# The last h chunk of three feed-forward stages, turned by VectorE a token tile at a time

## The chip, the cores and the metric

One core of one Trainium2 chip runs the kernel as a single program. The metric is the device time of one execution in microseconds, lower is better. TensorE (PE in the profile) multiplies, VectorE (DVE) and ScalarE (ACT) prepare its operands and take its results, and SyncE (SP) starts most of the transfers.

## The reference

A trunk of two layers over 256 tokens of 1024 channels, all float32. Each layer is a feed-forward stage, a mixer and a second feed-forward stage:

```python
def swiglu(x, w_gate, w_up, w_down):
    return (jax.nn.silu(x @ w_gate) * (x @ w_up)) @ w_down
...
    for l in range(DEPTH):
        x = x + 0.5 * swiglu(rms_norm(x, ffn1_norm[l]), ffn1_gate[l], ffn1_up[l], ffn1_down[l])
        h = rms_norm(x, mix_norm[l])
...
        x = x + merged @ w_out[l]
        x = x + 0.5 * swiglu(rms_norm(x, ffn2_norm[l]), ffn2_gate[l], ffn2_up[l], ffn2_down[l])
    return rms_norm(x, final_norm)
```

The feed-forward width is 2816. The change touches only the end of three of the four feed-forward stages; the fourth, which ends the kernel, has its own tail and stays.

## The kernel before, in words

**Tiles and split products.** The 256 tokens are two token tiles of 128. Every float32 operand of a large product is split in a rounded part (hi) and the rest (lo), and TensorE makes three matmuls for one product (`mm3`, L1474 to L1476). Weights come from memory as a stream of "units" of 128x2048 floats into a ring of three buffers `raw`. For each unit ScalarE writes `whi` (L582, in two halves; L603 whole, inside the loop) and VectorE writes `wlo = raw - whi` (L968 in halves; L963 whole). SyncE reloads a buffer when both `hi_done` and `lo_done` have passed for the unit in it.

**A feed-forward stage.** It goes over 11 chunks of 256 of the 2816 columns. For chunk i TensorE makes gate and up products of token tile 0 into bank `G[0]` and of tile 1 into `G[1]` (`gate_up`, 24 matmuls each). ScalarE makes a tanh (L654) and VectorE makes h out of it in two instructions (`swiglu`, L1069 and L1070). h has tokens on partitions, but the down product needs it as stationary operand with its channels on partitions, so it has to be turned. In all chunks but the last VectorE turns both token tiles together with 16 transposes of 32x32 blocks (`turn_h`, L1081, result in `hT`); ScalarE rounds the result (`round_h`, L660) and VectorE makes the rest (`rest_of_h`, L1087). The names of the profile differ a little from the code: `h`, `tg` and `hT` are slices of the tile `shared_q`, `hThi` and `hTlo` of `ybhi` and `yblo`, and `T` and `O` are the banks of `TO`.

**The end of a stage.** `down(last)` adds the product of the chunk before the last one, and right behind it `down(FI)` the product of the last chunk. Both take token tile 0 (banks `SC`) and then tile 1 (banks `TO`), 12 matmuls a tile. The last chunk's h is turned by TensorE: between the two token tiles of `down(last)` stand four transposes of 128x128 into the bank `T[0]` (L1572). ScalarE rounds that bank whole and VectorE makes the rest of it whole.

**What follows in order on each engine.** Every engine has a fixed order of its own and waits on semaphores. Behind the last chunk VectorE has the split of the next stage's first unit (unit 33 counted from the stage's start), half of unit 34, then `x_update(0)` (L1108), which adds the down product of tile 0 to x, the other half of unit 34, `lift_first` (L992) and `x_update(1)`. TensorE makes the "lift" of the next stage, eight transposes of the new x of tile 0 (L1490), ahead of the last six matmuls of `down(FI)`, and waits there for `x_up`, which `x_update(0)` counts up:

```python
                def lift_between(tok, half):
                    if tok and half:
                        m, nxt = after(l, occ)
                        lift(m, nxt, 0, 0)
                        lift(m, nxt, 0, 1)
```

Of the kernel before, what the change touches and what calls it, by code (L numbers as in the profile page):

```python
# [31 lines left out]
P = 128  # L32
# [94 lines left out]
def trunk(nc, x_in, pos_in, stream, small_in, w1_in, const_in, final_in, out):  # L127
    ctx = ExitStack()
    with ctx:
# [121 lines left out]
        tanh_done = sem("tanh_done")  # L251
        h_done = sem("h_done")
        ht_filled = sem("ht_filled")
        ht_hi_done = sem("ht_hi_done")
        ht_lo_done = sem("ht_lo_done")
        acc_done = sem("acc_done")
# [322 lines left out]
        def _(act):  # L579
# [48 lines left out]
            def ffn(l, occ):  # L628
# [72 lines left out]
                if (l, occ) == (L - 1, 1):  # L701
                    for tok in range(TOKS):
                        sl = slice(tok * P, (tok + 1) * P)
                        act.wait_ge(last_turned, tok + 1)
                        act.activation(hThi[1][:, :, sl], last_turn[:, :, sl], ACT.Copy).then_inc(last_hi_done, 1)
                else:
                    split(l, at, 3 * last + 3)
                    round_h(o * FI + FI, 1, T[0][:, :])
                    m, which = after(l, occ)
                    split(l, at, FFN_UNITS + 1)  # L710
                    lift(m, which, 0)
                    square(lift_of(m, which), 0)
                    split(l, at, FFN_UNITS + 2)
                    square(lift_of(m, which), 1)
                    lift(m, which, 1)
# [233 lines left out]
        def _(dve):  # L949
# [75 lines left out]
            def ffn(l, occ):  # L1025
# [40 lines left out]
                def swiglu(g, tok, chain):  # L1066
# [4 lines left out]
                        h[:, tok, :], h[:, tok, :], rs_sq[:, tok : tok + 1], G[tok][:, FCH : 2 * FCH], ALU.mult, ALU.mult  # L1071
                    ).then_inc(h_done, 1)

                def turn_h(g):

                    dve.wait_ge(h_done, g * 2 + 2)
                    blocks = h.rearrange("p t (k c j) -> p t k c j", k=2, c=4)
                    turned = hT.rearrange("p k (t r i) -> p t k r i", t=TOKS, r=4)
                    for r in range(4):
                        for c in range(4):  # L1080
                            ins = dve.transpose(  # L1081
                                turned[32 * c : 32 * c + 32, :, :, r, :], blocks[32 * r : 32 * r + 32, :, :, c, :])
                    ins.then_inc(ht_filled, 1)
# [52 lines left out]
                steps.restart()  # L1136
                dve.wait_ge(ht_filled, o * FI + last)
                swiglu(o * FI + last, 0, steps.then)
                split(l, at, 3 * last + 2)
                if (l, occ) == (L - 1, 1):  # L1140
                    rest_of_tile(0)
                swiglu(o * FI + last, 1, steps.then)
                if (l, occ) == (L - 1, 1):
                    rest_of_tile(1)
                else:
                    split(l, at, 3 * last + 3)
                    rest_of_h(o * FI + FI, 1, T[0][:, :])
                    m, which = after(l, occ)
                    split(l, at, FFN_UNITS + 1, 0)
                    x_update(0)  # L1150
                    split(l, at, FFN_UNITS + 1, 1)
                    lift_first(m, which)
                    x_update(1)
                    split(l, at, FFN_UNITS + 2)
                    lift_second(m, which)
# [315 lines left out]
        def _(pe):  # L1471
# [42 lines left out]
            def ffn(l, occ):  # L1514
# [49 lines left out]

                    ins.then_inc(unit_used if tok else gu_filled, 1)

                def turn_h(n):

                    pe.wait_ge(h_done, n * 2)
                    for k in range(2):  # L1570
                        for tok in range(TOKS):
                            ins = pe.transpose(  # L1572
                                T[0][:, k * S + tok * P : k * S + (tok + 1) * P], h[:, tok, k * P : (k + 1) * P], ident)
                    ins.then_inc(ht_filled, 1)

                def down(n, base, u, first=False, between=None, turn=None):


                    s, j = u % RING, 1 if between else 0
                    pe.wait_ge(ht_lo_done, n)  # L1580
                    for tok in range(TOKS):
                        sl = slice(tok * P, (tok + 1) * P)
                        for half in range(2):
                            if between:
                                between(tok, half)
                            if turn is not None and tok and half == 0:
                                turn_h(turn)
                            for k in range(2):
                                if tok == 0 and half == 0:
                                    pe.wait_ge(lo_done, part_value(u, k, base))  # L1590
                                c = k * D + half * 512
                                ins = mm3(
                                    ACC[tok][half][:, :], hThi[j][:, k, sl], hTlo[j][:, k, sl], whi[s][:, c : c + 512],
                                    wlo[s][:, c : c + 512], first and k == 0, between is not None and k == 1,
                                )
# [59 lines left out]
                if (l, occ) == (L - 1, 1):  # L1655
                    last_downs()
                else:
                    down(o * FI + last, l * LAYER_UNITS, at + 3 * last + 1, turn=o * FI + FI)
                    down(o * FI + FI, l * LAYER_UNITS, at + 3 * last + 2, between=lift_between)

            def mixer(l):
# [401 lines left out]
```

## Time and profile before

| | before |
|---|---|
| median of 3 runs | 1185.83 us (1185.78 to 1185.97) |
| the profiled execution, its own time | 1186.04 us |
| its span from first to last instruction | 1184.3 us |
| PE busy | 1174.6 us, 99% |
| DVE busy | 971.7 us, 82% |
| ACT busy | 605.8 us, 51% |
| mean granted TensorE clock | 0.998 |

The profiled execution takes 1.7 us more than its span, for what lies around the first and the last instruction. Times in rows of a timeline are microseconds from the start of the span. A matmul's duration holds its way through the array, so successive matmuls overlap, and what one costs is the distance between two starts.

### The profile page before, as it was taken

What the parts mean: (1) busy time and instruction counts of PE and PEld (TensorE: products, weight loads), DVE (VectorE), ACT (ScalarE), POOL (GpSimd) and SP (SyncE); (2) the same over time, 40 slices, a digit from 0 to 9 for tenths busy, and PEclk for the clock granted to TensorE, in tenths of its full rate; (3) what the DMA queues carried; (4) which work ended last, traced back from release to release, by engine and by line L of the source; (5) the groups of instructions that cost most, each with busy time, mean ns of one, the idle gap of its engine ahead of it and who ended that gap; (6) DMA issues with size and microseconds to landing.
All of it is one profiled execution on the core that took longest, in us unless ns stands there. A gap on an engine that the chain in (4) does not pass through costs nothing.

```text
span 1184.3 us, 18758 instructions
## 1 busy us (share of the span) xinstructions
PE 1174.6 (99%) x6446; PEld 966.9 (82%) x6446; DVE 971.7 (82%) x2002; ACT 605.8 (51%) x935; POOL 75.2 (6%) x151
## 2 busy tenths in 40 slices
PE   9999999999999999999999999999999999999997
PEld 7888888887778888888888888888877888888886
DVE  8988887588878698888798888875889796988887
ACT  5544446556654454444464444465576545444443
POOL 5300000420000000000000000024100000000000
PEclk9999999999999999999999999999999999999999
DMA  9655554553444465555565555545533544655544
GB/s 376 233 190 178 199 190 165 190 175 116 149 174 178 178 227 181 178 210 179 211 230 195 197 193 213 183 148 187 167 127 135 206 183 162 225 183 207 200 176 156
DMA packets 37144, 223.53 MB, mean 189 GB/s; under 512 B 6753, under 2 KB 9441, under 8 KB 11233
## 3 DMA queue, kind: packets, MB, share of 16 engines
q1 hardware_dynamic: 35360, 216.36, 51.1%
q10 hardware_dynamic: 1696, 6.43, 1.6%
q8 instruction: 35, 0.57, 0.2%
q14 instruction: 21, 0.16, 0.0%
q0 software_dynamic: 32, 0.00, 0.0%
HBM read 218.58 MB, written 1.05 MB: 185 GB/s over the span
## 4 chain that ended last, share of the span: by engine, by line
PE 99%; DVE 1%; ACT 0%; issue 0%; DVEq 0%; ACTq 0%
PE G L1474 24%; PE G L1475 24%; PE G L1476 24%; PE SC L1475 3%; PE SC L1476 3%; PE SC L1474 3%; PE TO L1476 3%; PE TO L1475 3%; PE TO L1474 3%; PE SC L1721 2%; PE TO L1769 2%; PE TO L1711 1%; PE TO L1490 1%; PE TO L1821 0%; PE TO L1851 0%; PE SC L1512 0%
## 5 line engine op out<-in xcount | busy, mean ns | idle before, releaser
L1474 PE MATMUL G<-whi,xhi 128*128 128x512 f32 x1184 | 463.5, 391 | 1.2 <-DVE wlo L1036 1.0
L1476 PE MATMUL G<-whi,xlo 128*128 128x512 f32 x1184 | 457.5, 386 | 0.0
L1475 PE MATMUL G<-wlo,xhi 128*128 128x512 f32 x1184 | 457.4, 386 | 0.0
L963 DVE TENSOR_TENSOR wlo<-raw,whi 128x2048 fp32r<-128x2048 f32 x108 | 247.3, 2290 | 70.1 <-ACT whi L603 69.0
L603 ACT ACTIVATE whi<-raw 128x2048 fp32r<-128x2048 f32 x108 | 206.8, 1915 | 189.1 <-PE TO L1476 115.1
L1474 PEld LDWEIGHTS G<-whi,xhi 128*128 128x128 f32 x1184 | 222.4, 188 | 54.6 <-issue 7.1
L1476 PEld LDWEIGHTS G<-whi,xlo 128*128 128x128 f32 x1184 | 222.4, 188 | 45.4
L1475 PEld LDWEIGHTS G<-wlo,xhi 128*128 128x128 f32 x1184 | 222.6, 188 | 42.9
L968 DVE TENSOR_TENSOR wlo<-raw,whi 128x1024 fp32r<-128x1024 f32 x175 | 209.5, 1233 | 41.0 <-ACT whi L582 40.1
L582 ACT ACTIVATE whi<-raw 128x1024 fp32r<-128x1024 f32 x179 | 179.4, 1054 | 78.4 <-PE G L1476 70.6
L1081 DVE STREAM_TRANSPOSE shared_q<-shared_q 32x128 f32<-32x128 f32 x640 | 193.6, 302 | 8.3
L660 ACT ACTIVATE ybhi<-shared_q 128x512 fp32r<-128x512 f32 x40 | 25.3, 633 | 104.0 <-DVE shared_q L1081 104.0
L1474 PE MATMUL TO<-whi,ybhi 128*128 128x512 f32 x176 | 69.0, 392 | 0.0
L1474 PE MATMUL SC<-whi,ybhi 128*128 128x512 f32 x176 | 68.7, 390 | 0.0
L654 ACT ACTIVATE shared_q<-G,stat 128x256 f32<-128x256 f32 x88 | 41.8, 475 | 52.5 <-PE G L1476 48.6
L1476 PE MATMUL TO<-whi,yblo 128*128 128x512 f32 x176 | 68.6, 390 | 0.0
L1476 PE MATMUL SC<-whi,yblo 128*128 128x512 f32 x176 | 68.5, 389 | 0.0
L1475 PE MATMUL TO<-wlo,ybhi 128*128 128x512 f32 x176 | 68.5, 389 | 0.0
L1475 PE MATMUL SC<-wlo,ybhi 128*128 128x512 f32 x176 | 68.5, 389 | 0.0
L768 ACT ACTIVATE probs<-sm,stat 128x128 f32<-128x128 f32 (+1 forms) x96 | 42.5, 444 | 46.5 <-DVE stat L1223 46.5
L486 POOL TENSOR_TENSOR rot<-z,trig 128x64 f32<-128x64 f32 (+3 forms) x14 | 9.5, 677 | 757.6 <-ACT z L725 757.3
L1070 DVE SCALAR_TENSOR_TENSOR shared_q<-shared_q,stat,G 128x256 f32<-128x256 f32 x88 | 42.3, 481 | 3.1
(213 smaller groups left out, 1038.3 us busy)
## 6 DMA issues: line engine op xcount, KB each, us to landing
raw<-stream SPq DMA_DIRECT2D x200, 1024.0 KB, 4.8
gates<-w_in ACTq DMA_DIRECT2D x2, 2048.0 KB, 9.2
z<-z SPq DMA_DIRECT2D x32, 64.0 KB, 4.4
x<-x_in SPq DMA_DIRECT2D x4, 256.0 KB, 5.9
raw<-stream SPq DMA_DIRECT2D x2, 512.0 KB, 5.4
small<-small_in ACTq DMA_DIRECT2D x2, 414.5 KB, 3.5
const<-const_in SPq DMA_DIRECT2D x1, 690.0 KB, 12.0
z<-zkv SPq DMA_DIRECT2D x32, 16.0 KB, 2.1
```

Source lines behind the costliest of these rows:

```text
L582: act.activation(whi[s][:, c], raw[s][:, c], ACT.Copy).then_inc(hi_done, 1)
L603: act.activation(whi[s][:, :], raw[s][:, :], ACT.Copy).then_inc(hi_done, PARTS)
L654: act.activation(tg[:, tok, :], G[tok][:, 0:FCH], ACT.Tanh, scale=rs_half[:, tok : tok + 1]).then_inc(tanh_done, 1)
L660: act.activation(hThi[j].rearrange("p k t -> p (k t)"), turned, ACT.Copy).then_inc(ht_hi_done, 1)
L768: ins = act.activation(p[:, hh * w : hh * w + n], sm[:, hh * w : hh * w + n], ACT.Exp, scale=0.125, bias=negmax[:, hh : hh + 1], accum_out ...
L963: dve.tensor_tensor(wlo[s][:, :], raw[s][:, :], whi[s][:, :].bitcast(F32), ALU.subtract).then_inc(lo_done, PARTS)
L968: dve.tensor_tensor(wlo[s][:, c], raw[s][:, c], whi[s][:, c].bitcast(F32), ALU.subtract).then_inc(lo_done, 1)
L1070: dve.scalar_tensor_tensor(h[:, tok, :], h[:, tok, :], rs_sq[:, tok : tok + 1], G[tok][:, FCH : 2 * FCH], ALU.mult, ALU.mult).then_inc(h_d ...
L1081: ins = dve.transpose(turned[32 * c : 32 * c + 32, :, :, r, :], blocks[32 * r : 32 * r + 32, :, :, c, :])
L1474: pe.matmul(o, ahi, bhi, start=first, stop=False)
L1475: pe.matmul(o, ahi, blo, start=False, stop=False)
L1476: return pe.matmul(o, alo, bhi, start=False, stop=last)
```

## The change

In the three stages, the four transposes on TensorE go, and with them the parameter `turn` of `down`. VectorE turns the last chunk's h instead, each token tile by itself with 16 block transposes (`turn_tile`), tile 0 right behind its `swiglu` and tile 1 behind its own. ScalarE rounds each tile by itself, and VectorE makes the rest of each tile by itself (`rest_of_turned`). Three new semaphores tell tile 0's steps apart from tile 1's. On VectorE the split of unit 33 now stands behind the rest of tile 1.

```diff
@@ scalar engine, end of a stage @@
-                    split(l, at, 3 * last + 3)
-                    round_h(o * FI + FI, 1, T[0][:, :])
+                    for tok in range(TOKS):
+                        sl = slice(tok * P, (tok + 1) * P)
+                        if tok:
+                            act.wait_ge(ht_filled, o * FI + FI)
+                        else:
+                            act.wait_ge(tile_turned, o + 1)
+                        act.activation(hThi[1][:, :, sl], hT[:, :, sl], ACT.Copy).then_inc(
+                            ht_hi_done if tok else tile_hi_done, 1)
+                        if tok == 0:
+                            split(l, at, 3 * last + 3)
@@ vector engine, new functions @@
+                def turn_tile(g, tok):
+
+                    dve.wait_ge(h_done, g * 2 + tok + 1)
+                    blocks = h[:, tok, :].rearrange("p (k c j) -> p k c j", k=2, c=4)
+                    turned = hT.rearrange("p k (t r i) -> p t k r i", t=TOKS, r=4)
+                    for r in range(4):
+                        for c in range(4):
+                            ins = dve.transpose(
+                                turned[32 * c : 32 * c + 32, tok, :, r, :], blocks[32 * r : 32 * r + 32, :, c, :])
+                    ins.then_inc(ht_filled if tok else tile_turned, 1)
+
+                def rest_of_turned(n, tok):
+                    sl = slice(tok * P, (tok + 1) * P)
+                    if tok:
+                        dve.wait_ge(ht_hi_done, n)
+                    else:
+                        dve.wait_ge(tile_hi_done, o + 1)
+                    dve.tensor_tensor(
+                        hTlo[1][:, :, sl], hT[:, :, sl], hThi[1][:, :, sl].bitcast(F32), ALU.subtract
+                    ).then_inc(ht_lo_done if tok else tile_lo_done, 1)
@@ vector engine, end of a stage @@
                 swiglu(o * FI + last, 0, steps.then)
+                if (l, occ) != (L - 1, 1):
+                    turn_tile(o * FI + last, 0)
                 split(l, at, 3 * last + 2)
...
+                    rest_of_turned(o * FI + FI, 0)
+                    turn_tile(o * FI + last, 1)
+                    rest_of_turned(o * FI + FI, 1)
                     split(l, at, 3 * last + 3)
-                    rest_of_h(o * FI + FI, 1, T[0][:, :])
@@ tensor engine @@
-                def turn_h(n):
-
-                    pe.wait_ge(h_done, n * 2)
-                    for k in range(2):
-                        for tok in range(TOKS):
-                            ins = pe.transpose(
-                                T[0][:, k * S + tok * P : k * S + (tok + 1) * P], h[:, tok, k * P : (k + 1) * P], ident)
-                    ins.then_inc(ht_filled, 1)
-
-                def down(n, base, u, first=False, between=None, turn=None):
+                def down(n, base, u, first=False, between=None):
...
-                    pe.wait_ge(ht_lo_done, n)
                     for tok in range(TOKS):
+                        if between and tok == 0:
+                            pe.wait_ge(tile_lo_done, o + 1)
+                        elif between or tok == 0:
+                            pe.wait_ge(ht_lo_done, n)
                         sl = slice(tok * P, (tok + 1) * P)
                         for half in range(2):
                             if between:
                                 between(tok, half)
-                            if turn is not None and tok and half == 0:
-                                turn_h(turn)
...
-                    down(o * FI + last, l * LAYER_UNITS, at + 3 * last + 1, turn=o * FI + FI)
+                    down(o * FI + last, l * LAYER_UNITS, at + 3 * last + 1)
```

VectorE at the end of the first feed-forward stage, before: from the last chunk's `swiglu` of tile 0 to `x_update(0)` and the half unit behind it.

```order
L1069 SCALAR_TENSOR_TENSOR shared_q<-shared_q,G 128x256
L1070 SCALAR_TENSOR_TENSOR shared_q<-shared_q,stat,G 128x256
L968 TENSOR_TENSOR wlo<-raw,whi 128x1024 x2
L1069 SCALAR_TENSOR_TENSOR shared_q<-shared_q,G 128x256
L1070 SCALAR_TENSOR_TENSOR shared_q<-shared_q,stat,G 128x256
L968 TENSOR_TENSOR wlo<-raw,whi 128x1024 x2
L1087 TENSOR_TENSOR yblo<-TO,ybhi 128x512
L968 TENSOR_TENSOR wlo<-raw,whi 128x1024
L1108 SCALAR_TENSOR_TENSOR x<-SC,x 128x512 x2
L968 TENSOR_TENSOR wlo<-raw,whi 128x1024
```

The same stretch of VectorE now. Its lines are numbered anew: L1080 and L1081 are `swiglu`, L979 the split, L1092 and L1102 the new functions, L1140 `x_update`.

```order
L1080 SCALAR_TENSOR_TENSOR shared_q<-shared_q,G 128x256
L1081 SCALAR_TENSOR_TENSOR shared_q<-shared_q,stat,G 128x256
L1092 STREAM_TRANSPOSE shared_q<-shared_q 32x2x32 x16
L979 TENSOR_TENSOR wlo<-raw,whi 128x1024 x2
L1080 SCALAR_TENSOR_TENSOR shared_q<-shared_q,G 128x256
L1081 SCALAR_TENSOR_TENSOR shared_q<-shared_q,stat,G 128x256
L1102 TENSOR_TENSOR yblo<-shared_q,ybhi 128x2x128
L1092 STREAM_TRANSPOSE shared_q<-shared_q 32x2x32 x16
L1102 TENSOR_TENSOR yblo<-shared_q,ybhi 128x2x128
L979 TENSOR_TENSOR wlo<-raw,whi 128x1024 x3
L1140 SCALAR_TENSOR_TENSOR x<-SC,x 128x512 x2
L979 TENSOR_TENSOR wlo<-raw,whi 128x1024
```

Two runs of 16 transposes have come in, one rest has become two, and the split of unit 33 has moved behind the second rest, where it stands in one row with the half of unit 34; all of it is ahead of `x_update(0)`.

TensorE in the middle of `down(last)`, before: the last three matmuls of token tile 0, the turn, and the first three of tile 1.

```order
L1474 MATMUL SC<-whi,ybhi 128x512
L1475 MATMUL SC<-wlo,ybhi 128x512
L1476 MATMUL SC<-whi,yblo 128x512
L1572 MATMUL TO<-const,shared_q 128x128 x4
L1474 MATMUL TO<-whi,ybhi 128x512
L1475 MATMUL TO<-wlo,ybhi 128x512
L1476 MATMUL TO<-whi,yblo 128x512
```

TensorE at that place now.

```order
L1510 MATMUL SC<-whi,ybhi 128x512
L1511 MATMUL SC<-wlo,ybhi 128x512
L1512 MATMUL SC<-whi,yblo 128x512
L1510 MATMUL TO<-whi,ybhi 128x512
L1511 MATMUL TO<-wlo,ybhi 128x512
L1512 MATMUL TO<-whi,yblo 128x512
```

The four transposes have gone, and nothing has come in their place.

## Rows read from the trace of the kernel before

**Rows 1.** The page: busy time by engine, and the chain that ended last.

```profile
PE 1174.6 (99%) x6446; PEld 966.9 (82%) x6446; DVE 971.7 (82%) x2002; ACT 605.8 (51%) x935; POOL 75.2 (6%) x151
...
PE 99%; DVE 1%; ACT 0%; issue 0%; DVEq 0%; ACTq 0%
```

**Rows 2.** Timeline of TensorE around the first stage's end: start, length, line, tiles, count.

```profile
181.85 0.60 PE L1572 MATMUL TO<-const,shared_q 128*128 128x128 f32 x4
182.20 0.47 PE L1474 MATMUL TO<-whi,ybhi 128*128 128x512 f32 x1
...
185.03 0.39 PE L1474 MATMUL SC<-whi,ybhi 128*128 128x512 f32 x1
...
187.75 0.39 PE L1474 MATMUL TO<-whi,ybhi 128*128 128x512 f32 x1
...
189.12 1.04 PE L1490 MATMUL TO<-const,x 128*128 128x128 f32 x8
189.91 0.48 PE L1474 MATMUL TO<-whi,ybhi 128*128 128x512 f32 x1
```

**Rows 3.** Timeline of VectorE over the same end; in brackets the idle time before and what ended it.

```profile
167.62 5.04 DVE L1081 STREAM_TRANSPOSE shared_q<-shared_q 32x128 f32<-32x128 f32 x16
...
175.95 0.48 DVE L1070 SCALAR_TENSOR_TENSOR shared_q<-shared_q,stat,G 128x256 f32<-128x256 f32 x1
177.75 2.36 DVE L968 TENSOR_TENSOR wlo<-raw,whi 128x1024 fp32r<-128x1024 f32 x2 [1.32 <-ACT whi L582]
180.03 0.41 DVE L1069 SCALAR_TENSOR_TENSOR shared_q<-shared_q,G 128x256 f32<-128x256 f32 x1
...
180.88 2.35 DVE L968 TENSOR_TENSOR wlo<-raw,whi 128x1024 fp32r<-128x1024 f32 x2
183.15 0.68 DVE L1087 TENSOR_TENSOR yblo<-TO,ybhi 128x512 fp32r<-128x512 f32 x1
186.38 1.23 DVE L968 TENSOR_TENSOR wlo<-raw,whi 128x1024 fp32r<-128x1024 f32 x1 [2.55 <-ACT whi L582]
187.95 1.29 DVE L1108 SCALAR_TENSOR_TENSOR x<-SC,x 128x512 f32<-128x512 f32 x2 [0.34 <-PE SC L1476]
...
190.93 2.16 DVE L992 SCALAR_TENSOR_TENSOR xlo<-TO,small,xhi 128x128 fp32r<-128x128 f32 x8 [0.56 <-ACT xhi L613]
```

**Rows 4.** Lines L1081 and L1245: durations in ns, least/median/most.

```profile
L1081 DVE STREAM_TRANSPOSE shared_q<-shared_q x640: 292/303/310, 24.6 to 1158.9; 32x128 f32<-32x128 f32 x160
...
L1245 DVE STREAM_TRANSPOSE probs<-probs x18: 1245/1245/1248, 268.0 to 924.5; 128x1024 f32<-128x1024 f32 x18
```

**Rows 5.** Timeline of ScalarE at the first end, and behind the second.

```profile
179.32 0.48 ACT L654 ACTIVATE shared_q<-G,stat 128x256 f32<-128x256 f32 x1 [0.65 <-PE G L1476]
...
603.25 2.01 ACT L582 ACTIVATE whi<-raw 128x1024 fp32r<-128x1024 f32 x2 [0.35 <-PE G L1476]
```

**Rows 6.** The page: transfers of weight units, KB each, us to landing.

```profile
raw<-stream SPq DMA_DIRECT2D x200, 1024.0 KB, 4.8
```

**Rows 7.** Timeline of VectorE: `x_update(0)` in the other two stages.

```profile
590.19 1.29 DVE L1108 SCALAR_TENSOR_TENSOR x<-SC,x 128x512 f32<-128x512 f32 x2 [0.34 <-PE SC L1476]
...
772.29 1.29 DVE L1108 SCALAR_TENSOR_TENSOR x<-SC,x 128x512 f32<-128x512 f32 x2 [0.34 <-PE SC L1476]
```

**Rows 8.** Windows of TensorE: length, busy (count), granted clock, DMA share, GB/s.

```profile
200.00:600.00 400.00, 399.98 (x2383) 1.00 0.50 177
...
1177.00:1178.00 1.00, 0.26 (x2) 1.00 0.47 188
...
1179.00:1180.00 1.00, 0.00 (x0) 0.67 0.00 0
1180.00:1181.00 1.00, 0.00 (x0) 0.50 0.00 0
```

**Rows 9.** Timeline of TensorE at the kernel's start: the warm-up products.

```profile
1.50 2.93 PE L1512 MATMUL SC<-ychi 128*128 128x512 f32 x6 [1.50 <-DVE ychi L1425]
...
5.48 2.09 PE L1512 MATMUL SC<-ychi 128*128 128x512 f32 x8
```

More of the change, by code:

```diff
@@ L253, in trunk @@
         ht_filled = sem("ht_filled")
+        tile_turned = sem("tile_turned")
+        tile_hi_done = sem("tile_hi_done")
+        tile_lo_done = sem("tile_lo_done")
         ht_hi_done = sem("ht_hi_done")
```

## The prediction

> **What bounds the kernel now.** I read the page first. TensorE is busy for 1174.6 us, and the chain that ended last is TensorE for 99% [rows 1]; from 200 to 600 us it is busy in 399.98 of 400 us [rows 8]. So every microsecond taken off TensorE's own work comes off the kernel, and every microsecond that TensorE waits is added to it in full, since no later idle stretch could swallow it. VectorE is busy 82% [rows 1], but an average says nothing of the end of a stage. For that I read the timelines of TensorE and VectorE side by side. TensorE runs through without a gap: the turn at 181.85, the first matmul of tile 1 at 182.20, `down(FI)` at 185.03, its tile 1 at 187.75, the lift at 189.12 [rows 2]. VectorE is not loose there: between 175.95 and 187.95 it waits three times, for 1.32, 2.55 and 0.34 us [rows 3]. Those 4.21 us are all that it can give before `x_update(0)` comes later, and TensorE's lift follows `x_update(0)` by little: the first half of x is there at 187.95 + 0.69 = 188.64 (half of the 1.29 us row, with the overlap), the second at 189.24, while TensorE starts its first four transposes at 189.12 and its second four some 0.38 us later (189.12 to 189.91 is 0.79 us for eight), at 189.50. The slack is 0.26 us.
>
> **What the change removes.** Four transposes on TensorE per stage. From 181.85 to 185.03 TensorE spends 3.18 us on the turn and the 12 matmuls of tile 1; the next 12, from 185.03 to 187.75, take 2.72 us [rows 2]. So a turn costs 0.46 us, and three cost 1.4 us. That is all the change can give: 0.12% of the time. 0.2%, or 2.4 us, is about what a measurement can tell from no change.
>
> **What it adds to VectorE.** Two runs of 16 transposes of 32x64 elements, a size that the trace does not show. It shows two sizes: 303 ns at 128 elements a partition and 1245 ns at 1024 [rows 4]. The line through both has 1.05 ns an element and 168 ns that do not depend on size, so 64 elements take 235 ns. Transposes of a run do not overlap: 16 of them last 5.04 us [rows 3], which is (5.04 − 0.30) / 15 = 0.316 us from start to start, 13 ns more than one lasts. I take 0.249 us for the small one. A run is 15 × 0.249 + 0.235 = 3.97 us, and two are 7.94 us: halving the tile has not halved the price. The bounds: nothing of the 303 ns is fixed, and a run is half of 5.04 = 2.52 us; or nothing shrinks, and it is 5.04 us. The two measured sizes say that the fixed part is over half, so I stay with the line.
>
> The Trainium skill (VectorE: DVE Perf Modes, the section on the TRN2 errata) gives a VectorE instruction from SBUF to SBUF 58 cycles and one for each element, at 0.96 GHz. This trace disagrees: that is 194 ns at 128 elements, where the row has 303. As an estimate by that page the small transpose takes 127 ns, a run 2.03 us, and the sum below would come to about 0.2 us a stage.
>
> **VectorE's new timetable, first stage.** `swiglu` of tile 0 ends at 176.43 [rows 3]. First run 176.47 to 180.44. Split of unit 32, two halves, which cost 180.03 − 177.75 = 2.28 us: to 182.75; ScalarE had its part ready long before. `swiglu` of tile 1, 180.88 − 180.03 = 0.85 us: to 183.60. Rest of tile 0, 128x256, about 0.41 us as L1069 at that width [rows 3]: 184.01. TensorE, 0.46 us ahead of before, wants it at 185.03 − 0.46 = 184.57, so no wait there, with 0.5 us in hand. ScalarE rounds tile 0 in between, some 0.45 us (L654 takes 0.48 at that width [rows 5]), hidden behind the split of unit 32. Second run 184.04 to 188.01. Rounding by ScalarE 0.03 + 0.42, all in the open since VectorE has nothing to do but wait for it: 188.46. Rest of tile 1: 188.50 to 188.91. TensorE wants tile 1 at 187.75 − 0.46 = 187.29 and waits here for 1.6 us. That wait costs nothing of its own, because the next one reaches further: behind the rest stand three half units (33 whole, half of 34) at 1.14 us each, start to start, from 188.84: to 192.25. Only there does `x_update(0)` start, where it started at 187.95. Half a row each: x is there at 192.94 and 193.54.
>
> TensorE has done six matmuls by 190.3, waits for the lift until 192.98, and its second four transposes start at 193.57, where they started at 189.50. **The stage ends 4.07 us later.** As a check: added are 7.94 us of runs, 0.9 us for the wait on ScalarE and the second rest, less 0.3 for the narrower first one, some 8.5 us; the 4.21 us of idle time take up half.
>
> From there all of VectorE, ScalarE and TensorE keep their old order and distances: ScalarE's lift starts 3.85 us later, `lift_first` (190.93 before) and `x_update(1)` follow it, all within TensorE's 4.07. The buffer of unit 33 is released at 191.1 instead of 183.2, 3.15 us behind the old start of `x_update(0)`. Its next unit is wanted soonest behind the second stage, where a feed-forward stage follows: there the release is at 590.19 + 3.15 = 593.3, the transfer needs 4.8 us [rows 6] and lands at 598.1, and ScalarE, which read it at 603.25 [rows 5], will now come at 607. SyncE's queue holds only such transfers there. The pattern is the same in all three stages: `x_update(0)` stands at 187.95, 590.19 and 772.29, each time behind a wait of 0.34 us [rows 3, 7]. Sum: 3 × 4.07 = 12.2 us. Made against the profiled execution, whose 1186.04 us are 0.2 above the median, that is 1198.2; on the median, 1198.0.
>
> **The clock.** Now TensorE stands still twice within 6 us, for 1.6 and 2.6 us, with six matmuls in between, and then does transposes. At the kernel's end TensorE's work stops at 1177.26, and the granted clock is 1.00 until 1179 and 0.67 on the mean of the next microsecond, so it falls from 2.4 to 1.2 GHz about 2.1 us later [rows 8]. A wait of 2.6 us can do the same. What a fall costs is seen best at the start: six products take 2.93 us, and soon after eight take 2.09, 0.24 us apart [rows 9]; six at that distance would take 5 × 0.24 + 0.39 = 1.59, so the slow ones cost 1.3 us more. That they ran at the lower level I infer from their distance alone. I take 1.3 us for each fall as the nearest row, nothing as the lower end, and twice that as the upper. I expect falls in two of the three stages, +2.6 us.
>
> **The rivals.**
>
> Late, and the clock falls at least once (the forecast): 1198.0 + 1.3 = 1199.3 to 1198.0 + 7.8 = 1205.8, likeliest 1198.0 + 2.6 = 1200.6. Chance 0.60.
>
> Late, and the clock stays at 1.00. For it: the six matmuls between the two waits, and no wait of 2 us in the body of the kernel that could be looked at. Time 1198.0, give or take a microsecond for the length of a run. Chance 0.22.
>
> Small transposes cost in proportion. Run 2.52 us, lateness 4.07 − 2 × 1.45 = 1.17 us a stage: 1189.3. Against it stands the line through two sizes. With values between this and the forecast, 0.06.
>
> Transposes do not shrink at all with the tile (a floor between 64 and 128 elements). Run 5.04, lateness 4.07 + 2.14 = 6.2 us a stage: 1204.5, and up to 1208 with the clock. Chance 0.07.
>
> Not slower. One mechanism: VectorE's 4.21 us of idle time take the two runs in whole. That needs a run of at most 3.97 − 4.07 / 2 = 1.93 us, 0.12 us a transpose. Below that x is there when TensorE comes, and with another 0.46 us off the chain the saved turn shows in full: 1185.83 − 1.4 = 1184.4. Against it: no transpose of the 640 took under 292 ns [rows 4], and less than half of that would have to do for half the elements. The page's formula, above, lies just beside this point (0.127 us), at 1186.4. Chance 0.05: 0.02 for a gain of over 0.2%, which the 1.4 us cannot reach by themselves, and 0.03 within 0.2%.
>
> **How the numbers follow.** The forecast and the steady-clock rival hold 0.82 and lie between 1197 and 1205.8. I widen that to 1195 for a run somewhat shorter than by the line (3.6 us is 2.2 us less over three stages) and to 1206. Slower by over 0.2%: 0.95.
>
> **What would show it.** Right: two runs of 16 transposes of about 4.0 us in each of three stages and none of L1572's successor on TensorE; an idle time of VectorE of about 0.45 us for ScalarE between the second run and its rest; `x_update(0)` without any wait before it, 4.3 us later than before against the stage's start; TensorE waiting for `hTlo` of tile 1 for about 1.6 us and for x for about 2.6; in the list of waits, TensorE on VectorE for some 4 us a stage, where it had none; mixer and loops of equal length. A granted clock under 1.00 in the microseconds behind a stage's end shows the clock. Wrong: a run of 2.5 or of 5 us, VectorE idle before `x_update(0)`, or a late unit: ScalarE waiting for `raw` behind a stage's end.

## The result

| | before | after |
|---|---|---|
| median | 1185.90 us (1185.78 to 1186.43, 4 runs) | 1199.07 us (1198.54 to 1200.16, 4 runs) |
| ratio | | 1.0112, 95% interval 1.01 to 1.0124 |
| span of the profiled execution | 1184.3 us | 1197.5 us |
| PE busy | 1174.6 us | 1177.4 us |
| DVE busy | 971.7 us | 994.2 us |

The changed kernel is 13.2 us, or 1.1%, slower. The forecast was 1200.6 us, the range 1195 to 1206.

The page of the changed kernel: its busy line, the chain that ended last by engine, and one row of the costliest groups:

```profile
PE 1177.4 (98%) x6434; PEld 967.5 (81%) x6434; DVE 994.2 (83%) x2101; ACT 606.4 (51%) x938; POOL 75.1 (6%) x151
...
PE 94%; DVE 5%; issue 0%; ACT 0%; DVEq 0%; ACTq 0%
...
L1510 PE MATMUL TO<-whi,ybhi 128*128 128x512 f32 x176 | 69.6, 396 | 4.3 <-DVE yblo L1102 4.3
```

The same row in the kernel before, and two rows of the list of waits of the changed kernel (us in total, times, longest):

```profile
L1474 PE MATMUL TO<-whi,ybhi 128*128 128x512 f32 x176 | 69.0, 392 | 0.0
```

```profile
PE TO L1526 <- DVE x L1140: 7.0, 3, 2.3
PE TO L1510 <- DVE yblo L1102: 4.3, 3, 1.4
```

In [rows 1] the chain was TensorE for 99% and VectorE for 1%. Now VectorE has 5% of it: at the end of each of the three stages the chain leaves TensorE for some 19 us (in the first from 173.9 to 192.9). Averages show next to nothing of it (VectorE went from 82% to 83% busy). TensorE waits for the rest of tile 1 and for x, once each in all three stages; the down product had no idle time ahead of it before.

The timeline of VectorE at the end of the first stage, to be laid beside [rows 3]:

```profile
175.96 0.48 DVE L1081 SCALAR_TENSOR_TENSOR shared_q<-shared_q,stat,G 128x256 f32<-128x256 f32 x1
176.47 3.98 DVE L1092 STREAM_TRANSPOSE shared_q<-shared_q 32x64 f32<-32x64 f32 x16
180.49 2.36 DVE L979 TENSOR_TENSOR wlo<-raw,whi 128x1024 fp32r<-128x1024 f32 x2
...
183.61 0.42 DVE L1102 TENSOR_TENSOR yblo<-shared_q,ybhi 128x256 fp32r<-128x256 f32 x1
183.95 3.97 DVE L1092 STREAM_TRANSPOSE shared_q<-shared_q 32x64 f32<-32x64 f32 x16
188.40 0.43 DVE L1102 TENSOR_TENSOR yblo<-shared_q,ybhi 128x256 fp32r<-128x256 f32 x1 [0.48 <-ACT ybhi L716]
188.75 3.49 DVE L979 TENSOR_TENSOR wlo<-raw,whi 128x1024 fp32r<-128x1024 f32 x3
192.15 1.28 DVE L1140 SCALAR_TENSOR_TENSOR x<-SC,x 128x512 f32<-128x512 f32 x2
```

The idle times of 1.32, 2.55 and 0.34 us have gone; all that is left is 0.48 us for ScalarE. `x_update(0)` (L1140) starts at 192.15 where it started at 187.95, and nothing stands between it and the row before: VectorE itself is what it waited for.

The timeline of TensorE over the same stretch, to be laid beside [rows 2]:

```profile
188.88 0.50 PE L1510 MATMUL TO<-whi,ybhi 128*128 128x512 f32 x1 [1.43 <-DVE yblo L1102]
...
192.89 1.25 PE L1526 MATMUL TO<-const,x 128*128 128x128 f32 x8 [2.35 <-DVE x L1140]
...
198.04 1.03 PE L1526 MATMUL TO<-const,x 128*128 128x128 f32 x8
```

The lift of tile 1 in the kernel before, in the first and in the second stage, and in the changed kernel in the second:

```profile
194.18 1.04 PE L1490 MATMUL TO<-const,x 128*128 128x128 f32 x8
...
596.66 1.03 PE L1490 MATMUL TO<-const,x 128*128 128x128 f32 x8
```

```profile
604.37 1.03 PE L1526 MATMUL TO<-const,x 128*128 128x128 f32 x8
```

TensorE stands still twice: 1.43 us for the rest of tile 1, and 2.35 us for x at the lift. The lift of tile 1 starts at 198.04; in the kernel before it started at 194.18. That is 3.86 us a stage. At the second stage's end it is 604.37 − 596.66 = 7.71 us, twice as much, so what lies between keeps its distances, and three stages make 11.6 us.

The other 1.6 us are in the third stage alone. The timeline of TensorE there, and windows of one microsecond (length, busy, granted clock, DMA share, GB/s):

```profile
784.94 1.57 PE L1526 MATMUL TO<-const,x 128*128 128x128 f32 x8 [2.35 <-DVE x L1140]
...
786.74 0.63 PE L1511 MATMUL TO<-wlo,ybhi 128*128 128x512 f32 x1
787.17 0.63 PE L1512 MATMUL TO<-whi,yblo 128*128 128x512 f32 x1
...
791.68 1.03 PE L1526 MATMUL TO<-const,x 128*128 128x128 f32 x8
```

```profile
784.00:785.00 1.00, 0.06 (x1) 1.00 0.87 164
785.00:786.00 1.00, 1.00 (x7) 0.87 0.70 254
786.00:787.00 1.00, 1.00 (x5) 0.50 1.00 418
...
788.00:789.00 1.00, 1.00 (x4) 0.50 0.55 188
789.00:790.00 1.00, 1.00 (x10) 0.93 1.03 434
```

The clock falls to 0.50 (1.2 GHz) at about 785.7, behind the same wait of 2.35 us that left it alone in the first and the second stage, and matmuls of 512 columns come 0.43 us apart where they come 0.23 apart at 2.4 GHz. From lift to lift this end takes 791.68 − 784.94 = 6.74 us; the first took 198.04 − 192.89 = 5.15. The fall costs 1.6 us. Sum: 11.6 + 1.6 = 13.2 us, which is the whole difference of the spans.

### The profile page after: what moved, and what is told of

Its sections match the earlier page's. It is cut to its first block, busy times and chain, and to the rows that moved or that the text cites. A ratio compares the mean times of both kernels' runs of the same rounds, so it can differ in the third digit from the quotient of the medians.

```text
span 1197.5 us, 18836 instructions
## 1 busy us (share of the span) xinstructions
PE 1177.4 (98%) x6434; PEld 967.5 (81%) x6434; DVE 994.2 (83%) x2101; ACT 606.4 (51%) x938; POOL 75.1 (6%) x151
## 4 chain that ended last, share of the span: by engine, by line
PE 94%; DVE 5%; issue 0%; ACT 0%; DVEq 0%; ACTq 0%
PE G L1510 24%; PE G L1512 23%; PE G L1511 23%; PE TO L1512 3%; PE TO L1511 3%; PE TO L1510 3%; PE SC L1512 3%; PE SC L1511 3%; PE SC L1510 3%; PE SC L1749 2%; DVE shared_q L1092 2%; PE TO L1797 2%; DVE wlo L979 1%; PE TO L1526 1%; PE TO L1739 1%; PE SC L1548 0%
## 5 line engine op out<-in xcount | busy, mean ns | idle before, releaser
L979 DVE TENSOR_TENSOR wlo<-raw,whi 128x1024 fp32r<-128x1024 f32 x175 | 209.3, 1233 | 29.5 <-ACT whi L585 28.5
L1081 DVE SCALAR_TENSOR_TENSOR shared_q<-shared_q,stat,G 128x256 f32<-128x256 f32 x88 | 42.3, 481 | 3.1
```

What stands on the lines that cost most here:

```text
L979: dve.tensor_tensor(wlo[s][:, c], raw[s][:, c], whi[s][:, c].bitcast(F32), ALU.subtract).then_inc(lo_done, 1)
L1081: dve.scalar_tensor_tensor(h[:, tok, :], h[:, tok, :], rs_sq[:, tok : tok + 1], G[tok][:, FCH : 2 * FCH], ALU.mult, ALU.mult).then_inc(h_d ...
```

## Experiments

Time marks of other kernels are read against their own first `swiglu` of the last chunk (at 175.50 us in the kernel before), since the very start of the kernel shifts all that follows by some tenths. Each ratio is to the kernel before on the same chip.

### What the change removes: TensorE's turn left out

The kernel before, with this edit:

```diff
-                    for k in range(2):
-                        for tok in range(TOKS):
-                            ins = pe.transpose(
-                                T[0][:, k * S + tok * P : k * S + (tok + 1) * P], h[:, tok, k * P : (k + 1) * P], ident)
-                    ins.then_inc(ht_filled, 1)
+                    pe.nop().then_inc(ht_filled, 1)
```

> The kernel before, with TensorE's four transposes per stage left out (ScalarE and VectorE round whatever the bank holds, so the last chunk's part of the down product is not computed rightly). It prices what the change removes. My theory: TensorE is never waited for by anything later than itself here, so 3 x 0.46 us come off: 1185.9 - 1.4 = 1184.5. Rival (something else sets the lift, x_update(0) at 187.95): x is there at 189.24, TensorE wants it at 189.04, so 3 x 0.26 us or less is gained and 1185.1 or more is measured.

Measured: 1184.63 us against 1185.98, ratio 0.9989 (0.998 to 0.9998). That is 1.35 us less, as worked out, though the interval alone allows 0.2 to 2.4. The trace is sharper: counted from the first `swiglu`, the lift of tile 1 starts 0.47 us earlier (193.26 − 175.05 against 194.18 − 175.50). TensorE's turn was on the path, and this is what taking it off TensorE can give.

### Runs of 4 and 8 transposes

The changed kernel with `for r in range(1)` and `for r in range(2)` in `turn_tile`, in place of `range(4)`, so that three quarters or half of the last chunk's h is left unturned.

> The changed kernel with 4 of the 16 transposes of each run (three quarters of h are not turned; stale values stand there). A run shrinks from 3.98 to 0.98 us, 6.0 us a stage. Theory that VectorE's lateness before x_update(0) is the whole price: VectorE waits again before x_update(0), TensorE waits nowhere, and the saved turn shows: 1184.5. Rival that the wait for each tile's rest (smaller pieces, two more hand-overs to ScalarE) costs by itself: 1185.9 or more stays.

> The changed kernel with 8 of the 16 transposes of each run (half of h is not turned). A run lasts 7 x 0.249 + 0.235 = 1.98 us, just over the break-even of 1.93 us in the prediction. x_update(0) starts at 188.17 instead of 192.15; x whole at 189.5, where TensorE's second four transposes stood before. Theory: 1185.9 within 0.5 us. Rival that the hand-overs or the clock carry part of the price: over 1187.

Measured: 1184.62 us (ratio 0.9989, 0.998 to 0.9998) and 1185.36 us (0.9996, 0.9987 to 1.0005), both against 1185.98. With runs of 4, 12 transposes fewer in each, the change does what it is for: VectorE waits before `x_update(0)` again, and the 1.4 us show. The row is from that kernel, whose first `swiglu` is at 175.28:

```profile
187.26 1.29 DVE L1140 SCALAR_TENSOR_TENSOR x<-SC,x 128x512 f32<-128x512 f32 x2 [0.34 <-PE SC L1512]
```

With runs of 8 that wait is gone, TensorE has none for VectorE in any of the three stages, and the time lies near that of before. The three new semaphores, the rounding in two pieces and the wait for each tile are all in both kernels, so by themselves they cost nothing that these runs can tell. What costs is the length of the runs.

### Added load alone: idle_16 and idle_32

The kernel before, with 16 or 32 small transposes that nobody reads, ahead of the half of unit 34:

```diff
                     rest_of_h(o * FI + FI, 1, T[0][:, :])
+                    for tok in range(1):    # range(2) for 32
+                        idle_turn(tok)
                     m, which = after(l, occ)
                     split(l, at, FFN_UNITS + 1, 0)
```

> The kernel before, TensorE's turn and all waits as they were, with 16 small transposes without use on VectorE ahead of the half of unit 34, behind the old rest. Output as the reference. 3.98 us there meet 2.55 + 0.34 us of idle time and 0.26 us of slack at the lift: x_update(0) at about 189.0, lateness 0.8 us a stage, 1185.9 + 2.4 = 1188.3. Rival (the new hand-overs, not VectorE's load, make the change slow): 1185.9.

> As idle_16, with 32 small transposes without use on VectorE. Output as the reference. 3.98 us more than idle_16 with no idle time left to meet them: 3 x 3.98 = 11.9 us over idle_16's 1187.5, so 1199.5, and more where the clock falls in TensorE's single wait of 4.5 us a stage (1.6 us each, up to 1204.3). Rival (TensorE is held by hand-overs, not by VectorE's load): under 1190.

Measured: 1187.54 us against 1186.02 (ratio 1.0013, 1.0003 to 1.0023), and 1204.65 us against 1185.77 (1.016, 1.0144 to 1.0175). Nothing of the change is in these kernels but the load on VectorE. The first 16 nearly disappear in idle time; I had 2.4 us for them and they cost 1.5. The next 16 find none: TensorE's wait at the lift goes from 0.35 us in idle_16 to 4.34, by their own 3.98 us, three times, and the clock adds the rest. TensorE in idle_32, first and second stage:

```profile
193.32 1.91 PE L1500 MATMUL TO<-const,x 128*128 128x128 f32 x8 [4.34 <-DVE x L1116]
...
601.60 1.97 PE L1500 MATMUL TO<-const,x 128*128 128x128 f32 x8 [4.34 <-DVE x L1116]
```

And a window of its second stage (length, busy, granted clock, DMA share, GB/s):

```profile
602.00:603.00 1.00, 1.00 (x7) 0.50 0.06 16
```

Eight transposes of a lift take 1.9 us there and 1.04 in [rows 2]: the clock is down for most of them. 3 × 4.34 us of waiting are 13.0 of the 18.9 us; the rest is mostly clock. From the lift of tile 0 to that of tile 1 the three stages take 6.61, 7.35 and 6.68 us, where the kernel before took 5.06, 5.30 and 5.06: 5.2 us more in all. The clock fell in all three stages, and the time is 0.3 us over the upper figure of the expectation.

### Both tiles in one run

The changed kernel, with `turn_h(last)` behind the `swiglu` of tile 1 and `rest_of_h` in place of the two `turn_tile` and `rest_of_turned`, and `round_h` on ScalarE:

```diff
-                    rest_of_turned(o * FI + FI, 0)
-                    turn_tile(o * FI + last, 1)
-                    rest_of_turned(o * FI + FI, 1)
+                    turn_h(o * FI + last)
+                    rest_of_h(o * FI + FI, 1, by_dve)
```

> VectorE turns both tiles of the last chunk in one run of 16 transposes of 32x128 behind the swiglu of tile 1, as in all other chunks; ScalarE and VectorE round and rest it whole. Output as the reference. VectorE has 5.04 instead of 7.95 us of transposes. Theory (the sum on VectorE before x_update(0) decides): x_update(0) at about 190.6 instead of 192.15, TensorE stands still once, for 2.7 us at the start of the last down product, and again for under 1 us at the lift: lateness about 2.4 us a stage, 1185.9 + 7.3 = 1193.2, up to 1.6 us more for each fall of the clock. Rival (the wait for the turned h decides, which comes 2.7 us late for tile 0 here): worse than the changed kernel, over 1199.

Measured: 1197.28 us against 1186.02, ratio 1.0093 (1.0076 to 1.011). That is 4.1 us over the base of my sum and inside what I had with falls (1193.2 + 3 × 1.6 = 1198.0). Timelines of VectorE and TensorE:

```profile
180.54 5.05 DVE L1105 STREAM_TRANSPOSE shared_q<-shared_q 32x128 f32<-32x128 f32 x16
...
191.61 1.29 DVE L1132 SCALAR_TENSOR_TENSOR x<-SC,x 128x512 f32<-128x512 f32 x2 [1.22 <-PE SC L1501]
```

```profile
187.03 0.80 PE L1499 MATMUL SC<-whi,ybhi 128*128 128x512 f32 x1 [2.76 <-DVE yblo L1111]
```

One run of 32x128 lasts 5.05 us where two of 32x64 last 7.95, so VectorE is done sooner. But it now waits 1.22 us for TensorE, which waited 2.76 us for the turned h and then worked at the lower clock: the granted clock falls to 0.50 in all three stages, at about 186.9 and 593.1 while TensorE still waits, and at 780.8, 1.3 us behind the wait, in the third. The rival, that the late h alone decides and the time passes 1199, did not hold; but neither does the sum on VectorE set this kernel alone. The single wait of 2.76 us brought the clock down three times out of three.

### x ahead of the splits

```diff
                     rest_of_turned(o * FI + FI, 1)
-                    split(l, at, 3 * last + 3)
-                    m, which = after(l, occ)
-                    split(l, at, FFN_UNITS + 1, 0)
                     x_update(0)
-                    split(l, at, FFN_UNITS + 1, 1)
+                    split(l, at, 3 * last + 3)
+                    m, which = after(l, occ)
                     lift_first(m, which)
                     x_update(1)
+                    split(l, at, FFN_UNITS + 1)
                     split(l, at, FFN_UNITS + 2)
```

> The changed kernel with x_update(0) right behind the rest of tile 1, then the split of unit 33, lift_first, x_update(1), and units 34 and 35 behind that. Output as the reference. Theory: TensorE's wait at the lift goes (x is there at 190.0, TensorE at 190.3), and the next thing is late instead: the split of unit 33 for the next stage's first product, then unit 34, some 1.2 to 1.8 us behind the times of the kernel before. 1185.9 + 3 x 1.8 = 1191.3, no fall of the clock. Rival (the total of VectorE's work up to the second lift decides, whatever its order): no better than 1197.5.

Measured: 1194.80 us against 1186.02, ratio 1.0073 (1.0056 to 1.009). The order does give back some 4.3 of the 13.2 us, so the splits ahead of x are part of the price. But I was 3.5 us too hopeful. The list of waits, TensorE on VectorE (us in total, times, longest):

```profile
PE TO L1509 <- DVE yblo L1102: 4.3, 3, 1.4
...
PE G L1509 <- DVE xlo L1003: 2.4, 3, 1.4
...
PE G L1509 <- DVE wlo L979: 0.7, 3, 0.3
```

The wait at the lift has gone. The wait for the rest of tile 1 is still there, 1.43 us a stage. Unit 34 is late as I had said: its first product starts 1.8 us later than before, counted from the first `swiglu` (196.96 − 175.72 against 194.97 − 175.50). Behind it the xlo of tile 1 (`lift_second`) is late, and TensorE waits another 0.5 to 1.4 us, which I had not followed. VectorE's backlog moved on to the next thing that TensorE wanted. The clock does not fall in this profile's three stages.

### TensorE kept busy in its waits

```diff
+                            if between:
+                                filler(6)
                             pe.wait_ge(ht_lo_done, n)
...
                         m, nxt = after(l, occ)
+                        filler(10)
                         lift(m, nxt, 0, 0)
```

`filler(n)` makes n products of 512 columns into `G[0]`, which is free there.

> The changed kernel with products without use on TensorE while it would stand still: 6 ahead of the wait for tile 1's rest and 10 ahead of the lift, into a bank that is free. They last 1.36 and 2.27 us, within the waits of 1.43 and 2.35 us. Theory: what the changed kernel takes beyond 3 x 3.86 us is the clock; with TensorE busy it never falls: 1185.9 + 11.6 = 1197.5, clock 1.00 throughout and runs closer together. Rival (the rest is not the clock): 1199.1 as before, and runs spread as before.

Measured: 1197.56 us against 1186.02, ratio 1.01 (1.0083 to 1.0117). TensorE, timeline of the first stage, and the granted clock in the third:

```profile
187.34 1.52 PE L1606 MATMUL G<-ychi 128*128 128x512 f32 x6
...
190.44 2.43 PE L1606 MATMUL G<-ychi 128*128 128x512 f32 x10
192.95 1.25 PE L1526 MATMUL TO<-const,x 128*128 128x128 f32 x8
```

```profile
786.00:787.00 1.00, 1.00 (x8) 1.00 1.06 451
```

The lift starts as late as before (192.95), and the clock stays at 1.00 until the kernel's last microseconds. The 1197.5 us of the pure lateness are what is left, and the spans say the same: 1195.9 − 1184.3 = 11.6 us. The intervals of this ratio and of the changed kernel's overlap, so it is the two traces, one with a fall of 1.6 us and one with none, that put the changed kernel's remaining 1.5 us down to the clock. Its runs from 1198.54 to 1200.16 fit with one to two falls among three stages. One part of the expectation did not come about: the runs with filler lie no closer together (1197.32 to 1198.72, the slowest with a mean granted clock of 0.999), so the spread is not the clock's alone.

### Tile 0 on VectorE, tile 1 on TensorE

The changed kernel; VectorE turns tile 0 only, and two transposes stand on TensorE between the two down products (not shown: tile 1 is then rounded from the bank `last_turn`):

```diff
                     rest_of_turned(o * FI + FI, 0)
-                    turn_tile(o * FI + last, 1)
-                    rest_of_turned(o * FI + FI, 1)
                     split(l, at, 3 * last + 3)
+                    rest_of_turned(o * FI + FI, 1)
@@ tensor engine @@
                     down(o * FI + last, l * LAYER_UNITS, at + 3 * last + 1)
+                    pe.wait_ge(h_done, (o * FI + FI) * 2)
+                    for k in range(2):
+                        ins = pe.transpose(last_turn[:, k, P : 2 * P], h[:, 1, k * P : (k + 1) * P], ident)
+                    ins.then_inc(ht_filled, 1)
```

> VectorE turns tile 0 (16 transposes), TensorE turns tile 1 with two transposes between the two down products. Output as the reference. VectorE's added 4.0 us fit into its 4.21 us of idle time: x_update(0) starts at about 187.7, TensorE pays for two transposes instead of four. Theory: 1185.9 - 3 x 0.2 = 1185.3, no wait of TensorE. Rival that any run of small transposes on VectorE makes x late: 1187 or more.

> The kernel of tile0_only once more, since its ratio of 0.9995 (0.9986 to 1.0004) left open whether its 0.5 us are real. Theory: 0.5 us less than before again. Rival: no difference, 0.2 us or less.

Measured twice: 1185.42 us against 1185.98, and 1185.50 against 1185.92, both times 0.9995 (0.9986 to 1.0004). The trace agrees with the sum (the lift of tile 1 stands 0.21 us a stage earlier than before), but the intervals hold no difference. It undoes the loss; that it is better than the kernel before is not shown.

### Two units split on GpSimd

The changed kernel, with GpSimd splitting two units at a stage's end, and also with `x_update(0)` ahead of unit 34 (not shown: the two calls of `split_end` on GpSimd):

```diff
+            def split_end(l, at):
+                for n in (at + FFN_UNITS - 1, at + FFN_UNITS):
+                    pool.wait_ge(lo_done, part_value(n, 0, l * LAYER_UNITS) - 1)
+                    for part in range(PARTS):
+                        s, c = n % RING, slice(part * PART, (part + 1) * PART)
+                        pool.wait_ge(hi_done, part_value(n, part, l * LAYER_UNITS))
+                        pool.tensor_tensor(
+                            wlo[s][:, c], raw[s][:, c], whi[s][:, c].bitcast(F32), ALU.subtract
+                        ).then_inc(lo_done, 1)
@@ vector engine: units 32 and 33 no longer split here @@
+                    x_update(0)
+                    dve.wait_ge(lo_done, part_value(at + FFN_UNITS, 1, l * LAYER_UNITS))
+                    split(l, at, FFN_UNITS + 1)
                     lift_first(m, which)
```

> The changed kernel with the splits (wlo = raw - whi) of the stage's last unit, 32, and of the next stage's first, 33, on GpSimd in place of VectorE in the three stages, and x_update(0) ahead of unit 34. Output as the reference. It takes 4.56 us off VectorE ahead of x_update(0), more than the lateness of 3.86. GpSimd's rows of before cost 611 ns at 64 and 1093 at 256 elements, so a half unit is put at 3 us, four at 12: unit 32 at about 184, TensorE wants it at 184.57; unit 33 at about 190, wanted at 191. Theory (VectorE's load ahead of x is the whole price): x_update(0) at about 187.5, the saved turn shows, 1184.5; if GpSimd's halves take over 3.3 us, TensorE waits for them instead and the time is 1186 or more. Rival (GpSimd's reads slow VectorE's own instructions beside them, or GpSimd is far slower): 1190 or more, with longer runs of transposes in the trace.

Measured: 1187.08 us against 1185.77, ratio 1.001 (1.0001 to 1.0019). With both full runs of transposes on VectorE, some 12 of the 13.2 us have gone: VectorE's load ahead of x is the price. The order alone had given back 4.3 of them. Why not all, the timelines of VectorE and GpSimd show:

```profile
181.34 1.62 DVE L1115 TENSOR_TENSOR yblo<-shared_q,ybhi 128x256 fp32r<-128x256 f32 x1
182.88 3.99 DVE L1105 STREAM_TRANSPOSE shared_q<-shared_q 32x64 f32<-32x64 f32 x16
```

```profile
177.91 9.66 POOL L542 TENSOR_TENSOR wlo<-raw,whi 128x1024 fp32r<-128x1024 f32 x4 [136.64 <-ACT whi L598]
```

The rest of tile 0 takes 1.62 us beside GpSimd's subtractions and 0.42 without them; the transposes beside them keep their 3.98. TensorE then waits 0.45 us for the rest of tile 1. The last kernel cut each of GpSimd's instructions in two:

> As pool_splits, with each of GpSimd's half units cut in two instructions of 512 columns. Output as the reference. In pool_splits the rest of tile 0 on VectorE (two SBUF inputs) took 1.62 us in place of 0.42 while GpSimd subtracted, and TensorE then waited 0.45 us for the rest of tile 1. Theory (such an instruction waits for GpSimd's current instruction to end): with pieces half as long it takes 1 us or less, the rest of tile 1 comes 0.6 us sooner, TensorE's wait there goes, and the time is 1184.8 to 1185.9. Rival (GpSimd slows it by sharing, whatever the piece): 1.6 us and 1187 again.

Measured: 1185.76 us against 1185.92, ratio 1.0 (0.9991 to 1.0009). The two rests on VectorE now:

```profile
180.92 0.64 DVE L1117 TENSOR_TENSOR yblo<-shared_q,ybhi 128x256 fp32r<-128x256 f32 x1
...
185.95 0.92 DVE L1117 TENSOR_TENSOR yblo<-shared_q,ybhi 128x256 fp32r<-128x256 f32 x1 [0.49 <-ACT ybhi L731]
```

They take 0.64 and 0.92 us, within the 1 us of the expectation's theory, and not the 1.6 us of its rival, and TensorE's wait for tile 1 is gone. The saved turn still does not show; TensorE waits 0.2 us a stage for `lift_first` instead. None of the kernels that compute the whole is shown to beat the kernel before.

## Why the prediction was right

**The price of a run** was right to 0.01 us: 3.98 and 3.97 us, forecast 3.97. The line through two other sizes held for the third (236 ns against 235), and so did the 13 ns between starts. The formula of the Trainium skill (VectorE: DVE Perf Modes, the section on the TRN2 errata) would have had 2.03 us, or 2.23 with these 13 ns, which that sum left out; the measurement decides against it. The prediction did not say that the same section calls the 58 cycles too low for the duration of a single instruction and puts the fixed part at about 150 cycles. As an estimate by that, 64 elements take 223 ns, near the 236 measured.

**The timetable** held within 0.1 us over 16 us of VectorE's work: 188.75 for the start of the splits (forecast 188.84), 192.15 for `x_update(0)` (192.25), TensorE's first product of tile 1 at 188.88 (188.91) and its lift at 192.89 (192.98). The 1.43 and 2.35 us of the rows stand beside 1.6 and 2.6 in the prediction mostly because a row counts idle time from the end of the last matmul and the prediction counted from the next start. Lateness 3.86 us a stage, forecast 4.07. Of the 0.2 us too much, 0.1 are in the list on VectorE, and 0.1 came back behind the lift: the first matmul behind it starts 3.99 us later than before (193.90 against 189.91), the next lift 3.86.

**That nothing downstream takes it up or adds to it** held: three times 3.86 us and the clock are the whole difference. Runs of 4, idle_16, idle_32 and pool_splits show the cause from three sides: less load on VectorE with all of the change's waits, more load with none of them, and the load carried elsewhere.

**What the change gives** was right and is measured by itself: 0.47 us a stage in the trace, and 1.35 us for the three turns, forecast 1.4.

**The clock** is the term that was mis-sized. I expected falls in two of three stages at 1.3 us each, 2.6 us. Filler puts the term at 1199.07 − 1197.56 = 1.5 us, and the profiled execution shows one fall, at 1.6 us. The price of one was taken somewhat low, and the number too high, and the two errors partly made up for each other; that 2.6 came as near to 1.6 as it did is in part luck. The price has a weak source too. It was inferred that the warm-up products ran at the lower level, but the granted clock over them is recorded as 1.00 (kernel before, window of TensorE):

```profile
2.00:3.00 1.00, 1.00 (x4) 1.00 0.79 210
```

Why they came slowly is not shown, and they are no record of a fall. In the changed kernel, two waits of 1.43 and 2.35 us with six matmuls between them brought the clock down in one stage of the three that were profiled, single waits of 2.76 and 4.34 us every time in the two profiles that have them. What decides between one end and the next in the changed kernel is not settled. The 1.0 us or so by which this term was too large makes up the distance from 1200.6 to 1199.07, together with the 0.6 us by which the lateness was too large.

**The rival with a break-even run of 1.93 us** was placed about right, though it did not come about: at 1.98 us (runs of 8) the kernel stands 0.6 us under that of before, within the interval, and at 0.98 us the turn's gain shows in full. One step of it was wrong: at 1.93 us the prediction's own sum gives no lateness against the kernel before, and so 1185.8 us and not 1184.4. For the full gain x must come another 0.46 us sooner, which by that sum is a run of 1.70 us. The traces agree: with runs of 8 the lift of tile 1 starts 0.16 us a stage earlier than before (193.68 − 175.16 against 194.18 − 175.50), with runs of 4 it is 0.47 us.

## What to carry to other kernels

Moving 0.46 us off the busiest engine is worth 0.46 us only if the engine that takes the work over has idle time for all that it takes there, ahead of the next thing that the first one wants; read it from both timelines at that place, not from the busy shares (82% here, with 4.2 us of idle time for 8 us of new work). A piece of work cut into two halves costs more than half each where instructions have a large fixed part: price the new size by a line through two sizes of the trace. Moving the backlog to a later place in the order gave back a third of the loss here, and then met the next wait.

## What the runs showed of the hardware

VectorE's subtraction of two SBUF tiles slows beside GpSimd's subtraction, and its transposes do not. 128x256 took 0.42 us alone, 0.50 to 1.62 us beside GpSimd's instructions of 128x1024 (2.41 us each), and 0.61 to 0.93 beside those of 128x512 (1.34 us each). The Trainium skill (GPSIMD Engine Reference, section Specifications) says that the SBUF interfaces are shared with VectorE, with contention for VectorE instructions with two SBUF inputs. These runs agree, and they add that a small instruction can take nearly four times its own length, which cutting the GpSimd instruction in two relieves. The ends of the rows say more: in both kernels and all three stages each such subtraction ends 0.1 to 0.3 us behind the end of a GpSimd instruction (in the first stage of pool_splits at 182.96, with GpSimd's second instruction ending at 177.91 + 9.66 / 2 = 182.74). That is how it would look if it had to wait for the instruction that GpSimd is in; sharing at a lower rate would not end there each time. This is read from twelve rows, and no run was made for it alone.

The granted clock fell in or shortly behind a wait of 2.76 us in three of three cases (one_run) and of 4.34 us in three of three (idle_32). In idle_32's second stage it stayed at 0.50 for some 7 us, about twice as long as elsewhere. It stayed up in two of three where 1.43 and 2.35 us were parted by six matmuls. Products without use in the waits kept it up in all three stages, and the kernel was not slower for them.
